# Up products of a feed-forward layer as seven block products instead of eight, with the down products fused in groups of four

**Profiler page.** The page is one execution under the profiler, slowest core; times in us unless marked ns, Lnnn a source line. Parts: engine busy times, 40 slices in busy tenths (PEclk is TensorE's granted clock), DMA queues, the critical chain, the costliest instruction groups (busy, mean ns, idle before and its releaser), DMA issues.

```text
span 1509.6 us, 30989 instructions
## 1 busy us (share of the span) xinstructions
PE 1466.7 (97%) x12032; PEld 1387.9 (92%) x12032; DVE 609.3 (40%) x1181; ACT 650.9 (43%) x1083; POOL 776.3 (51%) x668
## 2 busy tenths in 40 slices
PE   7999997999999999999999998999999999999998
PEld 6999964799999999999999697779999999999998
DVE  4045465443333332122451796863533333322224
ACT  5242664444334343222563556762443434432234
POOL 4665783155455454555446577415544545445542
PEclk9999988999999999999999999999999999999999
DMA  5331442232323223333324232122233222333332
GB/s 170 100 99 58 153 164 83 97 98 84 97 83 97 91 90 94 102 97 97 98 89 129 80 96 77 57 71 85 84 97 89 91 89 92 97 97 98 97 98 99
DMA packets 53025, 145.86 MB, mean 97 GB/s; under 512 B 5545, under 2 KB 18373, under 8 KB 52438
## 3 DMA queue, kind: packets, MB, share of 16 engines
q1 hardware_dynamic: 50534, 136.13, 29.3%
q10 hardware_dynamic: 2416, 8.72, 1.6%
HBM read 138.07 MB, written 6.76 MB: 96 GB/s over the span
## 4 chain that ended last, share of the span: by engine, by line
PE 87%; DVE 5%; DMA 3%; ACT 2%; issue 1%; POOL 1%; SPq 1%; ACTq 0%; DVEq 0%; POOLq 0%
PE PS L726 74%; PE PS L942 2%; DMA kcA<-in_cache_k 1%; PE PS L849 1%; PE PS L764 1%; PE PS L827 1%; PE PS L836 1%; PE PS L1221 1%; PE PS L824 1%; DMA w_raw<-in_w 1%; DMA biasC<-scratch_rows 1%; DVE act_lo L1889 0%; DVE st L2107 0%; PE PS L1306 0%; DVE sqsum L1880 0%
## 5 line engine op out<-in xcount | busy, mean ns | idle before, releaser
L512 POOL TENSOR_TENSOR w_lo<-w_raw,w_hi 128x512 fp32r<-128x512 f32 x428 | 594.6, 1411 | 662.0 <-ACT w_hi L1371 654.0
L726 PE MATMUL PS<-act_hi,w_hi 128*128 128x260 f32 x2464 | 701.5, 285 | 0.6 <-DVE act_lo L2166 0.5
L726 PE MATMUL PS<-act_lo,w_hi 128*128 128x260 f32 x2464 | 695.2, 282 | 0.0
L726 PE MATMUL PS<-act_hi,w_lo 128*128 128x260 f32 x2464 | 694.8, 282 | 0.0
L1371 ACT ACTIVATE w_hi<-w_raw 128x1024 fp32r<-128x1024 f32 x214 | 226.8, 1060 | 682.7 <-PE PS L726 661.8
L726 PEld LDWEIGHTS PS<-act_hi,w_hi 128*128 128x128 f32 x2464 | 463.4, 188 | 15.2 <-issue 13.0
L726 PEld LDWEIGHTS PS<-act_lo,w_hi 128*128 128x128 f32 x2464 | 463.8, 188 | 0.3
L726 PEld LDWEIGHTS PS<-act_hi,w_lo 128*128 128x128 f32 x2464 | 464.0, 188 | 0.0
L726 PE MATMUL PS<-h_hi,w_lo 128*128 128x260 f32 x704 | 198.8, 282 | 0.0
L726 PE MATMUL PS<-h_hi,w_hi 128*128 128x260 f32 x704 | 198.6, 282 | 0.0
L726 PE MATMUL PS<-h_lo,w_hi 128*128 128x260 f32 x704 | 198.5, 282 | 0.0
(11 more groups left out here) (348 smaller groups left out, 1820.1 us busy)
## 6 DMA issues: line engine op xcount, KB each, us to landing
w_raw<-in_w SPq DMA_DIRECT2D x214, 512.0 KB, 3.5
kcA<-in_cache_k SPq DMA_DIRECT2D x8, 512.0 KB, 7.0
biasC<-scratch_rows SPq DMA_DIRECT2D x12, 256.0 KB
vcA<-in_cache_v SPq DMA_DIRECT2D x4, 512.0 KB, 5.2
kcC<-in_pool_k SPq DMA_DIRECT2D x16, 128.0 KB, 3.0
vcC<-in_pool_v SPq DMA_DIRECT2D x16, 128.0 KB, 2.7
out_y<-x SPq DMA_DIRECT2D x7, 260.0 KB, 4.3
x<-in_xT SPq DMA_DIRECT2D x3, 520.0 KB, 6.9
```

Source lines behind the costliest of these rows:

```text
L512: ins = pool.tensor_tensor(out[at], t[at], u[at], op)
L726: mm = pe.matmul(PS[:, 2 * place + half, 0:HALF], w[:, s, j * P:(j + 1) * P], r[:, c, cols], start=first and n == 0 and i == 0, stop=last ...
```

**Old kernel.**

- time before, median of 3 runs: 1514.89 us (1512.84 to 1515.51)
- span of the profiled execution: 1509.6 us
- TensorE matmul busy (PE): 1466.7 us, 97%
- VectorE busy (DVE): 609.3 us, 40%
- ScalarE busy (ACT): 650.9 us, 43%
- GpSimd busy (POOL): 776.3 us, 51%
- share of the chain that ended last: PE: 87%

**Computes.**

```python
def ffn_ple(x, p_l, l, prm):
    hn = rmsnorm(x, prm['g_ffn'][l])
    x = x + (jax.nn.silu(hn @ prm['w_ff1'][l]) * (hn @ prm['w_ff3'][l])) @ prm['w_ff2'][l]
    u = rmsnorm(x, prm['g_ple'][l])
    return x + jax.nn.sigmoid(u @ prm['w_ple_gate'][l]) * (p_l @ prm['w_ple_proj'][l])
```

**Modification.** The gate block and the up block of one h-chunk are taken together as a two by two block matrix A (rows: gate, up; columns: the two halves of the 1024 features), and the normed activations as a two by two block matrix B (rows: halves of the features; columns: halves of the 520 columns). The product is made by Strassen's scheme in Winograd's form: seven products P1 to P7 of 4 chunks x 1 half x 3 = 12 matmuls, where there were eight. Four sums of weights (S1 to S4) are made by VectorE for each h-chunk and split into high and low parts, four sums of activations (T1 to T4) once for each layer. Three of the products go to PSUM banks where partial sums are read and added between them. The activations are normed ahead of the sums (`xn`), so the scale after the products is gone. The down product is no longer one sum over 22 h-chunks at the end: it is done in groups of four h-chunks, two output chunks beside each h-chunk of the next group, and each group is added into x by VectorE. The low parts of the down blocks move from GpSimd to VectorE; GpSimd makes those of three of the seven weight parts, VectorE those of the four sums. The evictions of the embedding's projection move from VectorE to ScalarE. The loops over f are written out. The core of the diff:

```diff
+        def act_quarter(t, k, half):
+
+            return t[:, 4 * k:4 * k + 4, HALF * half:HALF * half + HALF]
+
+        B11 = (act_quarter(act_hi, 0, 0), act_quarter(act_lo, 0, 0))
+        T1 = (act_quarter(act_hi, 0, 1), act_quarter(act_lo, 0, 1))
+        B21 = (act_quarter(act_hi, 1, 0), act_quarter(act_lo, 1, 0))
+        B22 = (act_quarter(act_hi, 1, 1), act_quarter(act_lo, 1, 1))
+        T2 = (t_hi[:, 0], t_lo[:, 0])
+        T3 = (t_hi[:, 1], t_lo[:, 1])
+        T4 = (t_hi[:, 2], t4_lo[:])
...
+        PRODUCT = dict(P1=(V_A11, "B11", 2, True), P2=(V_A12, "B21", 2, False), P3=(V_S4, "B22", 1, False),
+                       P4=(V_A22, "T4", 0, False), P5=(V_S1, "T1", 1, True), P6=(V_S2, "T2", 0, True),
+                       P7=(V_S3, "T3", 0, False))
+        BX, BY, BZ = 0, 1, 2
...
+        GROUPS = [(DG * g, min(DG, FC - DG * g)) for g in range((FC + DG - 1) // DG)]
...
+            def up_low(l, f, k):
+
+                n = 2 * f + (k == V_A22)
+                place = (2 * FC * l + n) % 3
+                at = DM // 2 * (k != V_A11)
+                pool.wait_ge(S("up_act"), count_of(UP_ACT, l, "high", k, f))
+                pool.tensor_tensor(v_lo[:, k, :], v_raw[:, place, at:at + DM // 2], v_hi[:, k, :].bitcast(F32),
+                                   ALU.subtract).then_inc(S("up_pool"), 1)
...
+                    if o == 2:
+                        norm_sum(3 * l + 1)
...
-                norm_sum(3 * l + 1)
-
-                def up(f, arrived):
-                    for u in range(2):
-                        pe.wait_ge(S("free_v"), f * 2 + (f0 + 16 + u))
-                        if u == 0 and arrived is not None:
-                            by_chunk(L["ff"], L["ff"] % 2, u, range(KC), arrived=arrived)
-                        else:
-                            block_products(f * 2 + (L["ff"] + u), (L["ff"] + u) % 2, u, EVERY, act_hi, act_lo)
-                up(0, act_chunk(3 * l + 1))
-                with pe.Fori(1, FC) as f:
-                    up(f, None)
-                with pe.Fori(0, KC - 1, 2) as j:
-                    for u in range(2):
-                        pe.wait_ge(S("free_v"), j + (f0 + 16 + 2 * FC + u))
-                        for i in range(3):
-                            chunks = [(c - 8 * i, c) for c in range(8 * i, min(8 * i + 8, FC))]
-                            pe.wait_ge(S("h_lo"), FC * l + 1 + min(8 * i + 8, FC))
-                            b = L["down"] + 3 * u + i
-                            block_products(j * 3 + b, b % 2, u, chunks, h_hi, h_lo, i == 0, i == 2)
...
+                def product(name, f):
+
+                    k, other, bank, fresh_bank = PRODUCT[name]
+                    if name == "P1" and f:
+                        pe.wait_ge(S("up_act"), count_of(UP_ACT, l, "g0", f - 1))
+                    elif name == "P2":
+                        pe.wait_ge(S("up_act"), count_of(UP_ACT, l, "p1", f))
+                    elif name == "P3":
+                        pe.wait_ge(S("up_dve"), count_of(UP_DVE, l, "p15", f))
+                    elif name == "P4":
+                        pe.wait_ge(S("up_dve"), count_of(UP_DVE, l, "c22", f))
+                    elif name == "P5" and f:
+                        pe.wait_ge(S("up_dve"), count_of(UP_DVE, l, "c12", f - 1))
+                    elif name == "P6" and f:
+                        pe.wait_ge(S("up_dve"), count_of(UP_DVE, l, "c21", f - 1))
+                    elif name == "P7":
+                        pe.wait_ge(S("up_dve"), count_of(UP_DVE, l, "u2", f))
+                    v_low_wait(pe, l, k, f)
+                    r_hi, r_lo = moving[other]
+                    for j in range(4):
+                        if f == 0 and j % 2 == 0:
+                            pe.wait_ge(S("n_lo"), NORMED[3 * l + 1] + moving_place(other, j))
+                        for i, (w, r) in enumerate(((v_hi, r_hi), (v_hi, r_lo), (v_lo, r_hi))):
+                            mm = pe.matmul(PS[:, bank, 0:HALF], w[:, k, j * P:(j + 1) * P], r[:, j, :],
+                                           start=fresh_bank and j == 0 and i == 0, stop=j == 3 and i == 2,
+                                           skip_group_check=True)
+                    mm.then_inc(S("u_p"), 1)
+
+                def down(g, m):
+
+                    c0, n = GROUPS[g]
+                    b = down_block(l, g, m)
+                    at = (KC * g + m) % 2
+                    pe.wait_ge(S("w_lo"), b + 1)
+                    pe.wait_ge(S("up_dve"), count_of(UP_DVE, l, "h_low", c0 + n - 1))
+                    pe.wait_ge(S("free_v"), f0 + 8 + KC * g + m)
+                    for half in range(2):
+                        cols = slice(HALF * half, HALF * half + HALF)
+                        for c in range(n):
+                            j = m % (2 if g < 5 else 4) * n + c
+                            place = (c0 + c) % KC
+                            for i, (w, r) in enumerate(((w_hi, h_hi), (w_hi, h_lo), (w_lo, h_hi))):
+                                mm = pe.matmul(PS[:, 4 + 2 * at + half, 0:HALF], w[:, b % 2, j * P:(j + 1) * P],
+                                               r[:, place, cols], start=c == 0 and i == 0,
+                                               stop=c == n - 1 and i == 2)
+                    mm.then_inc(S("w_used" if last_of_block(g, m) else "part"), 1)
+
+                for f in range(FC):
+                    g, m = f // DG - 1, 2 * (f % DG)
+                    product("P1", f)
+                    if f:
+                        product("P4", f - 1)
+                    product("P5", f)
+                    product("P2", f)
+                    product("P6", f)
+                    product("P3", f)
+                    if g >= 0:
+                        down(g, m)
+                    product("P7", f)
+                    if g >= 0:
+                        down(g, m + 1)
+                down(4, 4)
+                product("P4", FC - 1)
+                for m in range(5, KC):
+                    down(4, m)
                 for m in range(KC):
-                    pe.wait_ge(S("free_v"), f0 + 24 + 2 * FC + m)
+                    down(5, m)
...
+                def first_products(f):
+                    act.wait_ge(S("u_p"), done("P1", l, f))
+                    act.activation(sqsum[:, HALF * (f % 2):HALF * (f % 2) + HALF], PS[:, BZ, 0:HALF],
+                                   ACT.Copy).then_inc(S("up_act"), 1)
+
+                def gate_first(f):
+                    act.wait_ge(S("u_p"), done("P2", l, f))
+                    if f:
+                        act.wait_ge(S("up_dve"), count_of(UP_DVE, l, "a", f - 1))
+                    act.activation(tmp[:, 1, first], PS[:, BZ, 0:HALF], ACT.Copy).then_inc(S("up_act"), 1)
+
+                def h_high(f):
+                    act.wait_ge(S("up_dve"), count_of(UP_DVE, l, "h", f))
+                    if f >= KC:
+                        act.wait_ge(S("w_used"), L["down"] + 4 * (f // DG - 1))
+                    act.activation(h_hi[:, f % KC, :], tmp[:, 0, :], ACT.Copy).then_inc(S("up_act"), 1)
...
+                d0 = FREE_V * l + 2 + 8
+
+                def up_sum(f, k):
+
+                    F = FC * l + f
+                    name = {V_S1: "P5", V_S2: "P6", V_S4: "P3", V_S3: "P7"}[k]
+                    if f:
+                        dve.wait_ge(S("u_p"), done(name, l, f - 1))
+                    first_raw, second_raw = 2 * F, 2 * F + 1
+                    half = DM // 2
+                    a11, a12 = v_raw[:, first_raw % 3, 0:half], v_raw[:, first_raw % 3, half:DM]
+                    a21, a22 = v_raw[:, second_raw % 3, 0:half], v_raw[:, second_raw % 3, half:DM]
+                    if k == V_S1:
+                        dve.wait_ge(S(f"v_raw{first_raw % 3}"), 16 * (first_raw // 3 + 1))
+                        dve.wait_ge(S(f"v_raw{second_raw % 3}"), 16 * (second_raw // 3 + 1))
+                        t, u, op = a21, a22, ALU.add
+                    elif k == V_S2:
+                        dve.wait_ge(S("up_dve"), count_of(UP_DVE, l, "sum", V_S1, f))
+                        t, u, op = v_sum[:, V_S1, :], a11, ALU.subtract
+                    elif k == V_S4:
+                        dve.wait_ge(S("up_dve"), count_of(UP_DVE, l, "sum", V_S2, f))
+                        t, u, op = a12, v_sum[:, V_S2, :], ALU.subtract
+                    else:
+                        t, u, op = a11, a21, ALU.subtract
+                    dve.tensor_tensor(v_sum[:, k, :], t, u, op).then_inc(S("up_dve"), 1)
+
+                def up_low(f, k):
+
+                    if k == V_S1:
+                        dve.wait_ge(S("up_dve"), count_of(UP_DVE, l, "sum", V_S2, f))
+                    elif k == V_S2:
+                        dve.wait_ge(S("up_dve"), count_of(UP_DVE, l, "sum", V_S4, f))
+                    dve.wait_ge(S("up_act"), count_of(UP_ACT, l, "high", k, f))
+                    dve.tensor_tensor(v_lo[:, k, :], v_sum[:, k, :], v_hi[:, k, :].bitcast(F32),
```

(292 more changed lines are left out.)

264 lines of the change are left out of this document (186 added, 78 removed).

**Effect.** Slower: a run takes 3.5% more time than it did.

The changed kernel takes 1567.41 us (median of 4 runs, 1560.31 to 1571.57) against 1514.6 us before: 1.0352 times the time, 95% interval 1.0324 to 1.0381. It is 53 us slower, where 17 us less were forecast. The profiled execution has a span of 1564.9 us.

What follows compares the result with a forecast made beforehand. TensorE was taken to bound the up and down products, narrowly staying the bound after the change. Terms: -63 + 36 + 6 + 4 = -17 us, giving 1497 us, between 1470 and 1535.

Steps and rivals of the forecast that it cites:

- 46 us lost: Both layers: 36 us at the layer starts, 6 us in the first four h-chunks, 4 us of scattered waits.
- The saving of 63 us: Up products: 12 of 96 matmuls fewer per h-chunk, 12 x 22 x 2 layers x 119.5 ns, 63 us less.
- The feared way: Each h-chunk: sums and low parts cost 1.33 us, VectorE needs over 17 us; near 1545 us; slower given 0.23.
- The first four h-chunks: Without down products: TensorE takes 10.0 us, VectorE about as much or more; some 3 us lost in each layer.
- The start: Each layer's start: norm ends before the first product; VectorE some 24 us, TensorE 10 us of work; 18 us lost.
- one row of work on VectorE: Layer start: 8 normed chunks at about 1.03 us, 8 sums and 14 low parts at 0.7, some 24 us.

**Why the prediction was wrong.**

The forecast was 1497 us, from 63 us saved and 46 us lost; measured were 1567 us, with 57 us lost in layer 0 alone and about as much in layer 1. The main cause: at three edges of each feed-forward layer (its start, its first h-chunks and its tail) TensorE waits for helper work that stands in the wrong order in the in-order queues of VectorE, ScalarE and GpSimd. Reordering these queues alone, with the same instructions, took the kernel from 1567.41 to 1516.0 us, 1.0011 times the time before (0.9994 to 1.0027).

- **The saving of 63 us was right.** Where an h-chunk has down products beside it, it takes 15.82 us, 132 matmuls at the old 119.5 ns, and TensorE is never idle (250.7 of 250.7 us). VectorE, forecast at 12.6 to 14 us, was busy for 12.7 us of each 15.8. The feared way, in which contended sums make VectorE set the pace there, didn't come.
- **The first four h-chunks were put at 3 us for each layer; the second to fourth alone lost 16 us, and 2 more were lost behind them.** This step failed. It compared busy times, 10 us on either engine, and left out the order. VectorE reads the PSUM bank after product P7 (the read is c22 in the code) only after the gate's three operations on ScalarE, the product with the gate, the low part of the weight sum S4 and the next sum S3; TensorE has just one product, 1.4 us, between P7 and P4, which needs that bank. So P4 waited 13.0 us in four waits, 4.0 of them at the end of the first h-chunk and 9.0 in the next three. With c22 moved ahead the kernel was 18 us faster (1549.59 us), and the period of about 15 us became 12.0 us.
- **The rest of it is amount, and the amount was underrated.** At 12.0 us VectorE was busy for 11.1, since an operation of 0.69 us takes up to 1.6 us beside GpSimd. With GpSimd's low parts cut to 8 of 512 columns, in the kernel with all queues reordered, VectorE's operations were back at 0.69 us and the time fell by another 12 us, from 1516.0 to 1503.61 us. (That kernel leaves out most of those low parts; it shows where the time goes and is not one to use.) The Trainium skill, "SBUF — State Buffer", section "SBUF: two separate sides", says that VectorE operations with two SBUF inputs and GpSimd lock a shared port pair from each other for whole instructions; the trace agrees, an operation of 0.69 us becoming one of 1.4 to 1.6 us.
- **The start was put at 18 us for each layer, and lost 28 us.** The sum took one row of work on VectorE: normed chunks, sums and low parts of the activations, 24 us. It took 23 us (354.8 to 378.1 us). That this came so close is in part luck: VectorE was busy for only 20 of them, since a normed chunk took 0.7 us and not the 1.03 of the forecast, and it waited 3.3 us for TensorE's first products. What was missed are the queues ahead of that row. GpSimd had three low parts of the first h-chunk, whose high parts came late, ahead of those of the projection, and TensorE stood still for 10.0 us; VectorE had eight operations on the first h-chunk's weights, 335.9 to 347.3 us, ahead of the norm's last addition. GpSimd's two groups exchanged took 13 us off the kernel (1554.48 us); moving ScalarE's and VectorE's parts too gave 1551.62 us.
- **The tail wasn't in the sum, and lost 10 us for each layer.** Before, an output chunk of the down product had 22 x 6 matmuls, 15.8 us, over the addition, the low part and the square of the chunk before it. Fusing leaves 12 matmuls, 1.4 us, and the round trip of VectorE and ScalarE takes 2.78 us for a chunk. Staggered by one chunk it gave 14 us back (1553.5 us).
- **The low clock wasn't in the sum.** After the long waits TensorE ran for a while at the lower of its two levels: behind the 10.0 us wait a matmul came every 216 ns for 5.4 us, and behind a wait for c22 of 2.6 us the granted clock was 0.52 for 3.4 us. Counted in the timeline of layer 0, some 110 matmuls came at that pace and not every 119.5 ns, which makes about 11 of the 57 us, shared by the start (4), the second to fourth h-chunk (5) and the two behind them (2).

Could the change have paid? In the best order tried, some 31 us are still lost in each layer against 31.5 us saved: 17 at the start (39.7 us for 22.4 us of work), 7 in the second to fourth h-chunk (37.2 for 30.1), 5 in the tail (23.0 for 18.1) and 2 elsewhere. That the amount of work is what is left at the start is argued and not shown: VectorE's row is longer than TensorE's work of 10 us there, but no run took work off that row alone. Some order is left too: in that kernel the norm's scale was ready at 342.8 us, and VectorE began its row at 347.1, behind the first h-chunk's weight operations, which no run moved behind it. The order and the amount together are the cause that the time isn't 63 us below that of before; the order alone is what made it slower.

**What to carry to other kernels.**

When helper work grows beside a busy engine, don't compare busy times over the whole stage: take the stretches in which the busy engine's own work is short, its start, its first rounds and its tail, and write down in order what each in-order queue does before the result that is needed next. Fusing a later stage into an earlier one also takes away the cover that the later stage gave to its evictions. Price helper operations by those rows in which the engine next door is at work as well.

**What the runs showed of the hardware.**

Here a wait of TensorE cost more than itself. Ahead of 2.6 us without a matmul (398.75 to 401.36 in the changed kernel) the granted clock was 1.00. Behind it the first matmuls still came every 0.12 us, to 402.1; then the clock was 0.52, and then 1.00 again (the stretch and its length, each engine's busy time and instructions, the granted clock, DMA share, GB/s):

```profile
393.00:398.70 5.70, 5.70 (x49) 5.54 (x47) 3.70 (x6) 3.26 (x7) 1.28 (x1) 1.00 0.17 65
...
402.00:405.40 3.40, 3.40 (x18) 3.40 (x18) 1.55 (x3) 1.56 (x3) 2.20 (x2) 0.52 0.45 148
405.50:413.00 7.50, 7.50 (x64) 7.50 (x63) 5.60 (x9) 3.42 (x7) 1.86 (x2) 1.00 0.22 70
```

In the second of these stretches a matmul came every 0.19 us, in the third every 0.117. The levels are 1.2 and 2.4 GHz; the 18 matmuls took 3.40 us instead of 2.15, so the wait of 2.6 us cost 1.3 us more. The Trainium skill, "TensorE: Matmul & The Clock Gate", section "Part 1: The HAM clock gate", says that the throttled state is the default and activity releases it; the trace agrees with that.
